# The mLSTM steps of a hybrid decoder trunk: TensorE's small products in two blocks instead of three, and the transposed h evicted by ScalarE

## The edit

In each step `sample_inter` moves from behind the scores to ahead of the numerator, and the scores move between numerator and state update, so that all of these stand in one block ahead of the projection; the projection's 24 products are cut 12 + 12 in place of 7 + 7 + 10. `hT_evac` moves from VectorE (one multiply) to ScalarE (four scaled copies), and stands there ahead of the step's exponentials. The scores and the transposed h share PSUM bank 1 within a step, as before, but now with no projection products between. `sample_inter` waits for one state fewer; `state_update` waits for the eviction of `sample_inter`.

```diff
         def state_update(u):
             ...
             wait(pe, "round_upd", min(u, N_ROUND))
+            wait(pe, "it_evac", min(u + 1, N_ROUND))
             ...
         def sample_inter(r):
             h, hf_ = r // 2, r % 2
-            wait(pe, "st_done", r)
+            wait(pe, "st_done", r - 1)
             pe.wait_ge(s(f"c_ld{hf_}"), 16 * 2 * (h + 1))
             wait(pe, "qg_done", 1)
             wait(pe, "cn_ready", r + 1)
             ...
         for it in range(S_P4 - S_P3):          # TensorE
             if 3 <= it <= NC + 1:
                 h_transposes(it - 2, it)
+            if 1 <= it <= N_ROUND:
+                sample_inter(it - 1)
             if 2 <= it <= NC + 1:
                 numerator(it - 1)
+            if it <= NC:
+                m_scores(it)
+            if 2 <= it <= NC + 1:
                 state_update(it - 1)
-            project(7)
+            project(12)
             if it == NC + 2:
                 h_transposes(NC, it)
                 numerator(0)
-            if it <= NC:
-                m_scores(it)
-            if 1 <= it <= N_ROUND:
-                sample_inter(it - 1)
-            project(7)
             if it == NC + 3:
                 h_transposes(0, it)
             if 1 <= it <= N_ROUND:
                 sample_round(it - 1)
             if it <= NC:
                 k_transposes(it)
-            project(10)
+            project(12)
             ...
+        def hT_evac(u):                        # ScalarE
+            _, off, n = unit_tokens(u)
+            v = H_ORDER.index(u) + 1
+            wait(act, "hT_done", v)
+            for h in range(MH):
+                last = A_(qmT[:, h, off:off + n], ps[:, 1, h * n:(h + 1) * n], ACT.Copy, scale=gmh[:, h:h + 1])
+            last.then_inc(s("hT_evac"), 1)
             ...
+            if it >= 3:
+                hT_evac(it - 2 if it <= NC + 2 else 0)
+            if 1 <= it <= N_ROUND and it % 2 == 1:
+                wait(act, "it_done", it)
+                A_(ITs[:, it // 2, :], ps[:, 4, IT0:IT0 + W1], ACT.Copy, scale=inter_msk[:, 0:1]).then_inc(s("it_evac"), 1)
             if it <= NC:
                 d_exp(it)
                 g_exp(it)
             if 2 <= it <= NC + 2:
                 h_squares(it - 1 if it <= NC + 1 else 0)
-            if 1 <= it <= N_ROUND and it % 2 == 1:
-                ...
             ...
-        def hT_evac(u):                        # VectorE
-            ...
         for it in range(S_P4 - S_P3):
             if it <= NC:
                 mask_weights(it)
-            if it >= 3:
-                hT_evac(it - 2 if it <= NC + 2 else 0)
+            if 1 <= it <= N_ROUND and it % 2 == 0:
+                inter_second(it - 1)
             ...
             if 2 <= it <= NC + 1:
                 state(it - 1)
-            if 1 <= it <= N_ROUND and it % 2 == 0:
-                inter_second(it - 1)
```

More of the change, by code:

```diff
@@ L1106, in _ @@
                 h_squares(it - 1 if it <= NC + 1 else 0)
-            if 1 <= it <= N_ROUND and it % 2 == 1:
-                wait(act, "it_done", it)
-                A_(ITs[:, it // 2, :], ps[:, 4, IT0:IT0 + W1], ACT.Copy, scale=inter_msk[:, 0:1]).then_inc(s("it_evac"), 1)
             if it <= NC:
@@ L1480, in h_scale @@
                 .then_inc(s("h_done"), 1)
-        def hT_evac(u):
[L1483 to L1487, removed]
         def splits(sub):
```

## What the kernel has to compute

```python
def step(carry, xs):                      # one chunk; all per head
    C, n, m = carry
    qc, kc, vc, ic, fc = xs
    ...
    Dm = jnp.exp(jnp.where(causal, logD, -jnp.inf))
    S = jnp.einsum('bhtd,bhsd->bhts', qc, kc) * Dm
    g = jnp.exp(b + m[..., None] - m_t)
    num = jnp.einsum('bhts,bhsv->bhtv', S, vc) + g[..., None] * jnp.einsum('bhtd,bhdv->bhtv', qc, C)
    den = jnp.sum(S, axis=-1) + g * jnp.einsum('bhtd,bhd->bht', qc, n)
    h = num / jnp.maximum(jnp.abs(den), jnp.exp(-m_t))[..., None]
    ...
    C_new = decay[..., None, None] * C + jnp.einsum('bhs,bhsd,bhsv->bhdv', w, kc, vc)
# then h = rms(h) * g_mh, gated, and projected with the attention's output
```

## The kernel as it stood

| what | number |
|---|---|
| time, median of 3 runs | 555.31 us (554.62 to 557.08) |
| profiled execution, its own time | 557.06 us |
| its span in the trace | 555.2 us |
| TensorE busy | 546.2 us (98%), granted clock 0.995 |
| VectorE / ScalarE / GpSimd busy | 280.5 / 210.7 / 141.1 us |
| chain that ended last | TensorE 79%, VectorE 12%, ScalarE 6% |
| eviction of the transposed h, VectorE (L1486) | 0.69 us in one instruction |
| first pair of projection products after small ones, a later pair | 0.57 us, 0.48 us |
| `sample_inter` products (L780), and the wait of TensorE behind them | 0.43 us, 0.20 us |

### Its profile

One profiled execution on the slowest core, in us unless ns is written; L12 is line 12 of the kernel. 1 busy time (PEld: TensorE's weight loads), 2 busy tenths in 40 slices (PEclk: granted clock), 3 DMA queues, 4 the chain that ended last, 5 costly groups with the idle time before them and its releaser, 6 DMA issues.

```text
span 555.2 us, 10442 instructions
## 1 busy us (share of the span) xinstructions
PE 546.2 (98%) x4325; PEld 506.3 (91%) x4325; DVE 280.5 (51%) x504; ACT 210.7 (38%) x545; POOL 141.1 (25%) x136
## 2 busy tenths in 40 slices
PE   8999999999999999999999999999999999999995
PEld 8999999999988989889889899899999998888874
DVE  6974655782166565630567776344423327043223
ACT  7912222331344545343655554244322334020011
POOL 0015433331133342441031221165322220011001
PEclk9989999999999999999999999999999999999999
DMA  8910100443132112213233321411133215043321
GB/s 302 323 57 0 39 2 1 145 117 111 39 115 64 57 56 64 71 35 111 61 114 85 90 58 52 115 45 40 38 82 110 76 39 190 0 176 127 113 96 57
DMA packets 36550, 48.20 MB, mean 87 GB/s; under 512 B 4160, under 2 KB 28544, under 8 KB 36488
## 3 DMA queue, kind: packets, MB, share of 16 engines
q1 hardware_dynamic: 27240, 43.02, 23.8%
q10 hardware_dynamic: 9264, 4.53, 3.0%
HBM read 39.96 MB, written 8.56 MB: 87 GB/s over the span
## 4 chain that ended last, share of the span: by engine, by line
PE 79%; DVE 12%; ACT 6%; issue 1%; DMA 1%; ACTq 0%; DVEq 0%; POOLq 0%; POOL 0%
PE ps L607 36%; PE ps L501 8%; PE ps L503 8%; PE ps L502 8%; PE ps L523 5%; ACT prob L1025 4%; DVE mx L1348 2%; DVE pT L1363 2%; DVE prob L1336 2%; DVE mx L1349 2%; PE ps L574 2%; PE ps L756 2%; PE ps L768 1%; PE ps L732 1%; PE ps L758 1%
## 5 line engine op out<-in xcount | busy, mean ns | idle before, releaser
L607 PE MATMUL ps<-x_hl,w_hi 128*128 128x352 f32 (+1 forms) x1104 | 275.6, 330 | 0.0
L607 PEld LDWEIGHTS ps<-x_hl,w_hi 128*128 128x128 f32 x1104 | 193.3, 188 | 6.2 <-issue 5.7
L607 PE MATMUL ps<-x_hl,w_lo 128*128 128x352 f32 (+1 forms) x552 | 181.1, 328 | 0.0
L607 PEld LDWEIGHTS ps<-x_hl,w_lo 128*128 128x128 f32 x552 | 103.6, 188 | 0.1
L1025 ACT ACTIVATE prob<-prob,nmx 128x160 f32<-128x160 f32 x64 | 26.7, 418 | 45.9 <-DVE sd L1351 45.9
L342 POOL TENSOR_TENSOR w_lo<-w_raw,w_hi 128x1024 fp32r<-128x1024 f32 x12 | 31.8, 2647 | 37.0 <-ACT w_hi L925 37.0
L1688 POOL TENSOR_TENSOR qmT<-qmT,sg 128x352 f32<-128x352 f32 (+1 forms) x24 | 24.8, 1033 | 58.1 <-DVE sg L1541 36.4
L1638 POOL TENSOR_TENSOR prob<-prob,rden 128x640 f32<-128x640 f32 x16 | 20.1, 1254 | 64.7 <-DVE rden L1357 64.7
L938 ACT ACTIVATE sg<-ps 128x352 f32<-128x352 f32 (+1 forms) x24 | 11.4, 474 | 63.5 <-PE ps L607 63.5
L503 PE MATMUL ps<-wt_hi,x_hl 128*128 128x324 f32 x112 | 34.8, 311 | 0.0
L501 PE MATMUL ps<-wt_hi,x_hl 128*128 128x324 f32 x112 | 34.8, 311 | 0.0
(11 more groups left out here) (251 smaller groups left out, 922.5 us busy)
## 6 DMA issues: line engine op xcount, KB each, us to landing
w_raw<-in_w_in_tiles SPq DMA_DIRECT2D x23, 512.0 KB, 3.7
w_raw<-in_w_out_tiles SPq DMA_DIRECT2D x8, 512.0 KB, 3.4
x_res<-in_x_prompt SPq DMA_DIRECT2D x8, 512.0 KB, 4.1
out_y_prompt<-y_out SPq DMA_DIRECT2D x7, 512.0 KB, 2.9
xT_raw<-in_x_T SPq DMA_DIRECT2D x6, 544.0 KB, 7.7
wt_raw<-in_w_tok SPq DMA_DIRECT2D x4, 648.0 KB, 11.2
Gt<-r_rows ACTq DMA_DIRECT2D x8, 256.0 KB, 3.3
Cs<-in_state_C SPq DMA_DIRECT2D x16, 128.0 KB, 2.3
```

Of the source, the lines that this page charges most:

```text
L607: last = mm(ps[:, 6 + sub % 2, 0:w], wt, xt, start=(at_ == 0), stop=(at_ == 23))
```

## Forecast, written ahead of the run

TensorE was taken to bound the mLSTM stage; 3.9 us of new idle time from the loop, about 0.5 us at the first scores, less 0.3 us for saved entries, led to 559.5 us, between 557.0 and 562.0 us in 8 of 10 cases.

## Measured

Slower: a run takes 0.92% more time than it did.

The kernel took 560.96 us (median of 6 runs, 560.25 to 562.71), beside 556.3 us before (median of 6); ratio 1.0092, 95% interval 1.0069 to 1.0114. That is slower by about 5.1 us (0.0092 x 556.3), or 3.8 to 6.3 us; the two medians are 4.7 us apart.

The account below looks back on a forecast made before the run.

Parts of the forecast that it names:

- The loop's length: From VectorE's copy through `sample_inter` to the next copy: 9.8 us plain, 11.05 us with weight split; 61.4 us, steps 1 to 7.
- The first wait: TensorE at `sample_inter` in step 2: no wait of its own counted, only 3.9 us growth between copies of steps 1 and 7.
- The entry saved: One entry fewer into TensorE's projection per step: about 0.1 us each, 0.3 us back in the steps without a wait.
- The first scores: At the stage's start, the first scores wait for the eviction of the projection block just ended: about 0.5 us.
- The counter-case: VectorE, rid of the eviction and its wait, runs ahead so the copy comes in time: only saved entries left, 554.3 us.
- ScalarE's evictions and the shared bank: Experiments' two rivals: four evictions ahead of ScalarE's exponentials, or scores on the transposed h's bank, cost the time; no chance given.

## Afterwards

### Why the direction and the size were nearly right, and which terms were mis-sized

**The main cause.** The change moved `sample_inter`, TensorE's product of q with the old sample states, to the head of its step, 4.7 us earlier (0.53 us behind the start of the h transposes in place of 5.22 us, step 4), while the copy on VectorE that it waits for stayed the last thing that VectorE does in the step before. TensorE, which sets the end of this stage, therefore stood idle for 4.9 us in four steps (1.46, 1.47, 0.29 and 1.73 us); the kernel lost 5.1 us (3.8 to 6.3), and all new waits of TensorE less the one that went are 5.3 us. Two edits show it from both sides. With nothing but that product moved ahead in the kernel before, the same wait appeared (3.0 us) and the kernel took 557.39 us beside 555.36. With the changed kernel kept whole, and VectorE doing the sample state and the copy ahead of the scaling of h and the weight split, the wait fell to 0.3 us and the kernel took 557.64 us in place of 560.96. That is still 2.1 us (1.2 to 2.9) above the kernel before, so not all of the loss came back: that edit made the h transposes wait 0.7 us more, and the new wait of the first scores, 0.6 us, stayed.

**The loop's length: the mechanism as predicted, the sum right in part by luck.** The prediction summed one round from copy to copy as 9.8 us, and 11.05 us with a weight split on VectorE, 61.4 us from step 1 to step 7. The trace after has 61.55 us, beside 57.50 before. But the first round was only 8.67 us (272.95 to 281.62): in step 2 the numerator has 8 products in place of 16, and VectorE's state is one copy of 0.69 us in place of 1.13 us. The other five rounds were each 0.1 to 0.4 us longer than summed: 10.10, 9.96 and 10.09 us without a split, 11.30 and 11.43 us with one. About 0.1 us of that is a misreading, as the split's full 1.22 us was taken out for a plain round, though the next operation starts 1.13 us behind it. The 1.2 us too much in the first round and the 1.3 us too little in the others cancelled. With the product moved alone, and so without the eight scores in the loop, the waits behind the later splits were 0.62 and 0.90 us, beside 1.47 and 1.73 us; the eviction of the transposed h was still on VectorE there, so the difference is not shown to come from the scores alone.

**The first wait: left out.** The sum began at the first copy, as if TensorE lost nothing by waiting for that one. It lost 1.46 us there, in step 2, where VectorE had the weight split behind step 1 to do; with the split behind the copy, 0.32 us. What was counted instead, as idle time, is the growth of 3.9 us between the first copy and the last (measured 4.05), and that is more than the later idle time, 3.49 us: TensorE's own work from the product of step 2 to that of step 8 is 58.07 us (61.56 less 3.49), 0.6 us more than the 57.50 us between the copies before. Waits of 1.46 + 3.49 us in place of 3.9 us: this term was too small by about 1 us. That is the most of the step from the forecast 4.2 us to the measured 5.1 us, though the interval, 3.8 to 6.3 us, holds both.

**The entry saved: worth nothing.** About 0.1 us for each entry into the projection was read from the first pair of products, 0.3 us in the steps without a wait. The projection's 24 products did become shorter, in step 3 from 4.57 to 4.46 us, and the scores from 0.98 to 0.89 us. But `sample_inter` works on 128 x 32 tiles and now stands between two groups of 128 x 128 ones: from the start of the transposes to the next group is 0.53 us in place of 0.43, and the numerator took 1.89 us in place of 1.79. So step 3, which waits for nothing in either kernel, is 9.99 us long before and after. The Trainium skill's page "TensorEngine Tiling (Array Packing)", section "Key Properties", says that changing the tiling mode drains TensorE; the 0.10 us more on either side of `sample_inter` is in keeping with that, and no run here takes the tile shape by itself.

**The first scores: as predicted.** They were put at 0.5 us of waiting for the projection's eviction, and 0.55 us was measured; with them ahead of all projection products of the first step nothing covers that eviction any more.

**The counter-case: did not happen.** The prediction asked what would follow if VectorE, free of the 0.69 us eviction and of its own wait for `sample_inter`, ran ahead far enough. It was free of both, and waited for TensorE in their place: ahead of the state it now sits idle 1.07 to 1.18 us, beside at most 0.19 us before, since the state update comes behind the scores.

**ScalarE's evictions and the shared bank** cost about 0.1 us in one step of the changed kernel, but only because `sample_inter` fills the time between the transposes and the scores. With that product put back behind nine projection products, the scores waited for ScalarE in the two steps with a weight split on ScalarE, which grew from 9.64 and 9.63 to 10.30 and 10.31 us, and the kernel took 557.91 us rather than the 556 to 557 expected.

### What to carry to other kernels

Before a consumer is moved ahead on the engine that sets the time, look up when its producer ends, step by step, in the trace before: a producer at the end of another engine's step leaves slack only for a consumer late in the next one. If it has no slack, sum the loop that the move closes, product to product, and compare it with the step; and count the first wait as well as the growth from then on. A break saved between groups of products is worth what a step without waits shows, and here, with another tile shape put between them, that was nothing (9.99 us before and after).

### What was not expected

The clock early in the kernel, far ahead of the change, differed between the profiled executions. Granted clock by stretches of 4 us, before and then after (the stretch; its length, the engines' busy time; granted clock, DMA share, GB/s):

```profile
28.00:32.00 4.00, 4.00 (x29) 4.00 (x28) 3.93 (x3) 0.69 (x1) 0.00 (x0) 1.00 0.40 164
32.00:36.00 4.00, 4.00 (x26) 3.97 (x25) 0.63 (x3) 0.00 (x0) 1.82 (x1) 0.77 0.00 0
36.00:40.00 4.00, 4.00 (x25) 3.72 (x24) 3.85 (x6) 0.60 (x1) 0.00 (x0) 0.81 0.02 4
```

```profile
32.00:36.00 4.00, 4.00 (x29) 3.75 (x29) 2.07 (x4) 0.47 (x1) 1.82 (x1) 1.00 0.00 0
36.00:40.00 4.00, 3.57 (x24) 3.30 (x24) 3.97 (x9) 0.13 (x1) 0.00 (x0) 1.00 0.02 6
```

In the first execution part of these 8 us ran at the lower of the two levels (1.2 GHz beside 2.4 GHz), though TensorE was busy all through and had been so in the stretch ahead; just before came 18 products of one column each among the last of the first tiles. Sixteen products that took 2.66 us after took 4.06 us there. The execution after kept the full clock with the same products. Of the four variants, the one with `sample_inter` put back (0.57 from 32 to 36 us) and the one with the copy ahead of the scaling of h (0.64 and 0.93) lost clock in the same place, and the other two did not. No run here told what decides it. Ahead of this stretch the two executions were 1.56 us apart, and 2.44 us behind it. For a change in the middle of a kernel, spans are better compared from a point behind such differences.
